# State updates over four row groups and four banks a call; attention products in alternating head halves

## What was changed

`outer` is called four times (after steps 7, 9, 11 and 13) and covers all four 32-row groups, one in each of banks 3, 4, 7 and 6. The counts that others wait for on `kv_ps` follow. In `scores` (streams) and `values` (prompt and streams) the loop over the two head halves becomes the innermost one, so that neighbouring products lie in different halves of the rows and columns (scores) or of the columns (values) of the array. In the streams' values the cached part of both key heads comes first, and the new part of both after it, under one start and one stop a half.

```diff
@@ -324,7 +324,7 @@
         GROUP_BANKS = ((7, 4), (5, 6))
         RANKS = {2: (3, 0), 0: (4, 0), 1: (4, 32)}
 
-        O_BANK, ST_BANK, M_BANK = (3, 4, 7), (5, 6), (5, 6, 5)
+        O_BANK, ST_BANK, M_BANK, S_BANK = (3, 4, 7), (5, 6), (5, 6, 5), (3, 4, 7, 6)
         STEPS = [(t, 4 * half + m) for half in range(2) for t in range(2) for m in range(4)]
 
         def slot_step(hf):
@@ -417,7 +417,7 @@
                     sp.dma_start(x[:, 0, :], A["x_prompt"][0, 0:P, :]).then_inc(x_in[0], 16)
                     sp.dma_start(x[:, 2, :], A["x_sample"].rearrange("b t d -> (b t) d")).then_inc(x_in[2], 16)
                 if i == 8:
-                    sp.wait_ge(kv_ps, 12)
+                    sp.wait_ge(kv_ps, 8)
                     sp.dma_start(x[:, 1, :], A["x_prompt"][0, P:2 * P, :]).then_inc(x_in[1], 16)
                 fetch_w(n, out_v[:, 4 * (i % 4):4 * (i % 4) + 4, c:c + QN], quad(w_slot(n)))
 
@@ -854,20 +854,20 @@
                 if s == 16:
                     pe.wait_ge(qs_sb, 1)
                     pe.wait_ge(past_sb, 4)
-                for u in range(2):
-                    out = bank[4 + u]
-                    r = slice(64 * u, 64 * u + 64)
-                    if s < 16:
-                        t, m = STEPS[s]
-                        nk = P * (t + 1)
-                        last = mm(out[:, 0:nk], zT[r, m, t * P:(t + 1) * P], kT2[r, m // 4, 0:nk], start=True, stop=True)
-                    else:
-                        b = s - 16
-                        for j in range(SWA_KV):
-                            q = q_s[r, b, j, :]
-                            mm(out[r, 144 * j:144 * j + 128], q, past_kT[r, b, j, :], start=True, stop=True)
-                            last = mm(out[r, 144 * j + 128:144 * j + 144], q, kT2[r, j, 256 + 16 * b:272 + 16 * b],
-                                      start=True, stop=True)
+                rows = (slice(0, 64), slice(64, 128))
+                if s < 16:
+                    t, m = STEPS[s]
+                    nk = P * (t + 1)
+                    for u, r in enumerate(rows):
+                        last = mm(bank[4 + u][:, 0:nk], zT[r, m, t * P:(t + 1) * P], kT2[r, m // 4, 0:nk], start=True, stop=True)
+                else:
+                    b = s - 16
+                    for j in range(SWA_KV):
+                        for u, r in enumerate(rows):
+                            mm(bank[4 + u][r, 144 * j:144 * j + 128], q_s[r, b, j, :], past_kT[r, b, j, :], start=True, stop=True)
+                        for u, r in enumerate(rows):
+                            last = mm(bank[4 + u][r, 144 * j + 128:144 * j + 144], q_s[r, b, j, :],
+                                      kT2[r, j, 256 + 16 * b:272 + 16 * b], start=True, stop=True)
                 last.then_inc(sc_ps, 1)
 
             def probs_T(s):
@@ -898,21 +898,25 @@
                 if s == 16:
                     pe.wait_ge(vnew_in, 16)
                 out = bank[4][:, 384:512]
-                for u in range(2):
-                    r = slice(64 * u, 64 * u + 64)
-                    if s < 16:
-                        t, m = STEPS[s]
-                        j = m // 4
-                        for kt in range(t + 1):
+                rows = (slice(0, 64), slice(64, 128))
+                if s < 16:
+                    t, m = STEPS[s]
+                    j = m // 4
+                    for kt in range(t + 1):
+                        for u, r in enumerate(rows):
                             last = mm(out[r, 0:P], kva[:, kt, 128 + 64 * j:192 + 64 * j],
                                       PT[:, s % 2, (2 * u + kt) * P:(2 * u + kt + 1) * P], start=(kt == 0), stop=(kt == t))
-                    else:
-                        b = s - 16
-                        for j in range(SWA_KV):
+                else:
+                    b = s - 16
+                    for j in range(SWA_KV):
+                        for u, r in enumerate(rows):
                             mm(out[r, 64 * j:64 * j + 64], cache_v[:, b, 64 * j:64 * j + 64],
-                               PT[:, s % 2, j * P + 64 * u:j * P + 64 * u + 64], start=True, stop=False)
+                               PT[:, s % 2, j * P + 64 * u:j * P + 64 * u + 64], start=(j == 0), stop=False, skip_group_check=True)
+                    for j in range(SWA_KV):
+                        for u, r in enumerate(rows):
                             last = mm(out[r, 64 * j:64 * j + 64], v_new[:, b, 64 * j:64 * j + 64],
-                                      PT[0:16, s % 2, 256 + j * P + 64 * u:256 + j * P + 64 * u + 64], start=False, stop=True)
+                                      PT[0:16, s % 2, 256 + j * P + 64 * u:256 + j * P + 64 * u + 64], start=False, stop=(j == 1),
+                                      skip_group_check=True)
                 last.then_inc(o_ps, 1)
 
             for n in range(20):
@@ -1044,17 +1048,18 @@
 
             def outer(n):
 
-                u, p, pair = n // 4, n // 2 % 2, n % 2
+                u, p = n // 2, n % 2
                 if n == 0:
                     pe.wait_ge(og_sb, 6)
                     pe.wait_ge(kk_sb, NT)
+                    pe.wait_ge(ogT_sb, 5)
                 else:
-                    pe.wait_ge(s_new, 4 + n)
+                    pe.wait_ge(s_new, 4 + 2 * n)
                 for hh in range(2):
                     h = 2 * p + hh
-                    for i in range(2):
-                        r = slice(64 * pair + 32 * i, 64 * pair + 32 * i + 32)
-                        last = mm(bank[3 + i][:, hh * DV:(hh + 1) * DV], kks[u][r, h * P:(h + 1) * P],
+                    for q in range(4):
+                        r = slice(32 * q, 32 * q + 32)
+                        last = mm(bank[S_BANK[q]][:, hh * DV:(hh + 1) * DV], kks[u][r, h * P:(h + 1) * P],
                                   vr[r, 0, 2, h * DV:(h + 1) * DV], start=True, stop=True)
                 last.then_inc(kv_ps, 1)
 
@@ -1134,8 +1139,8 @@
                     mixed_T(1, 1)
                 if i == 7:
                     mixed_T(2, 1)
-                if 8 <= i < 16:
-                    outer(i - 8)
+                if 7 <= i < 15 and i % 2:
+                    outer((i - 7) // 2)
 
             def last_block(t, k0, k1):
 
@@ -1929,7 +1934,7 @@
             def sample_states(n):
 
                 u, p, pair = n // 4, n // 2 % 2, n % 2
-                dve.wait_ge(kv_ps, 5 + n)
+                dve.wait_ge(kv_ps, 5 + n // 2)
                 dve.wait_ge(go_ps, 6)
                 for hh in range(2):
                     h = 2 * p + hh
@@ -1937,7 +1942,7 @@
                     for i in range(2):
                         q = 2 * pair + i
                         S = Sin[u][:, q, c]
-                        last = stt(S, S, dec[:, h, 16 + 2 * q + u:17 + 2 * q + u], bank[3 + i][:, hh * DV:(hh + 1) * DV],
+                        last = stt(S, S, dec[:, h, 16 + 2 * q + u:17 + 2 * q + u], bank[S_BANK[q]][:, hh * DV:(hh + 1) * DV],
                                    ALU.mult, ALU.add)
                 last.then_inc(s_new, 1)
 
```

## The computation

```python
# attention, sample: 8 streams, 16 new queries, 128 cached + 16 new keys, 2 key heads of 64 dims, 8 queries each
k = jnp.concatenate([k_past, k_new], axis=1)
v = jnp.concatenate([v_past, v_new], axis=1)
s = jnp.einsum('btjgd,bsjd->bjgts', q, k) * (SWA_HEAD_DIM ** -0.5)
p = softmax_with_sink(s, sink)
o = jnp.einsum('bjgts,bsjd->btjgd', p, v)
...
# gated linear attention, one block of 16 rows per stream: 4 heads, keys of 128, values of 256
s_new = (jnp.exp(b_last[:, 0])[..., None] * s
         + jnp.einsum('bshk,bshv->bhkv', k * jnp.exp(b_last - b), v))
...
x = x + gate1 * (concat(oa, rmsnorm(ob) * silu(r)) @ w_out)
x = x + gate2 * HierMoE(h)      # 32 experts, 2 per row
```

## Where the time went without the edit

| | before |
|---|---|
| median time (range of 3) | 1809.2 us (1808.55 to 1809.29) |
| profiled execution: its own time / span | 1807.56 us / 1806.0 us |
| PE busy, share of the span | 1694.2 us, 94% |
| DVE busy | 686.5 us, 38% |
| mean granted TensorE clock | 0.987 |
| chain that ended last | PE 78%, DMA 16%, DVE 4% |
| DMA engines, last half of the span | 99% busy, 425 to 429 GB/s |
| L1057 state updates, 64 records | 9.1 us busy, median 374 ns of one |
| L912 and L914 sample values, 64 records each | 10.5 and 10.4 us busy |
| L1019, 32-column products of 256, 64 records | 5.1 us busy |
| L907, prompt values, eight records of one step | 0.66 us |
| who waits for L1057 | DVE L1940 15.2 and 8.7 us |
| SyncE, 200 to 480 us | waited 223.3 us for PE L773 |

### Profiler output for the unedited kernel

The page is one execution under the profiler, slowest core; times in us unless marked ns, Lnnn a source line. Parts: engine busy times, 40 slices in busy tenths (PEclk is TensorE's granted clock), DMA queues, the critical chain, the costliest instruction groups (busy, mean ns, idle before and its releaser), DMA issues.

```text
span 1806.0 us, 23612 instructions
## 1 busy us (share of the span) xinstructions
PE 1694.2 (94%) x9621; PEld 856.2 (47%) x9621; DVE 686.5 (38%) x1355; ACT 191.7 (11%) x518; POOL 118.2 (7%) x263
## 2 busy tenths in 40 slices
PE   5999999999999999979999999999999999999993
PEld 2455454444455444456445544454445444544441
DVE  2012222225232230353543455345534553455376
ACT  3001111111211100111000000000000000000002
POOL 1031000000100130021000000000000000000000
PEclk9999999999999999989999999999999999999997
DMA  9998777665722586459999999999999999999981
GB/s 364 386 318 299 299 280 295 237 261 212 261 64 83 163 240 167 163 240 380 426 428 426 429 426 428 428 427 427 428 426 426 426 428 426 426 425 429 425 357 71
DMA packets 96632, 598.14 MB, mean 331 GB/s; under 512 B 12609, under 2 KB 14769, under 8 KB 61753
## 3 DMA queue, kind: packets, MB, share of 16 engines
q1 hardware_dynamic: 85106, 565.43, 77.1%
q0 software_dynamic: 11472, 31.95, 6.1%
HBM read 596.21 MB, written 11.62 MB: 337 GB/s over the span
## 4 chain that ended last, share of the span: by engine, by line
PE 78%; DMA 16%; DVE 4%; issue 1%; ACT 1%; SPq 0%; DVEq 0%; ACTq 0%; POOL 0%; POOLq 0%
PE bank L1256 18%; DMA ring<-in_w_expert_gate 14%; PE bank L1297 10%; PE bank L819 9%; PE bank L1281 8%; PE bank L1119 7%; PE bank L815 7%; PE bank L773 3%; PE bank L760 2%; PE bank L1146 2%; PE bank L739 2%; DMA ring<-in_w_ada 1%; PE bank L1239 1%; PE bank L764 1%; PE bank L1057 0%
## 5 line engine op out<-in xcount | busy, mean ns | idle before, releaser
L1256 PE MATMUL bank<-ring,zbuf 128*64 128x256 f32 x4096 | 471.7, 383 | 17.7 <-DMA ring<-in_w_expert_gate 16.9
L1256 PEld LDWEIGHTS bank<-ring,zbuf 128*64 128x64 f32 x4096 | 290.4, 137 | 238.1 <-issue 86.1
L1281 PE MATMUL bank<-ring,hbuf 128*64 128x512 f32 x1024 | 226.8, 595 | 24.0 <-ACT hbuf L1637 24.0
L1297 PE MATMUL bank<-zbuf,modr 64*128 64x512 f32 x768 | 193.0, 616 | 6.3 <-DVE stat L2267 3.3
L819 PE MATMUL bank<-ring,hbuf 128*128 128x512 f32 x384 | 174.2, 599 | 2.9 <-ACT xbuf L1416 2.6
L2199 DVE TENSOR_TENSOR hbuf<-bank,dbuf 128x512 f32<-128x512 f32 x192 | 123.5, 685 | 97.6 <-PE bank L1297 95.8
L1281 PEld LDWEIGHTS bank<-ring,hbuf 128*64 128x64 f32 x1024 | 72.8, 137 | 155.9 <-issue 150.2
L815 PE MATMUL bank<-hbuf,ring 128*128 128x384 f32 x384 | 133.8, 495 | 1.2 <-ACT zbuf L1412 0.8
L1119 PE MATMUL bank<-ring,zbuf 128*128 128x512 f32 x288 | 127.0, 596 | 3.1 <-DVE ring L1940 1.9
L2204 DVE TENSOR_TENSOR xbuf<-xbuf,hbuf 128x512 f32<-128x512 f32 x192 | 124.1, 688 | 3.3
L819 PEld LDWEIGHTS bank<-ring,hbuf 128*128 128x128 f32 x384 | 70.2, 190 | 83.6 <-issue 82.6
(11 more groups left out here) (395 smaller groups left out, 1207.7 us busy)
## 6 DMA issues: line engine op xcount, KB each, us to landing
ring<-in_w_expert_up SPq DMA_DIRECT2D x64, 2048.0 KB, 18.9
ring<-in_w_expert_gate SPq DMA_DIRECT2D x64, 2048.0 KB, 21.1
ring<-in_w_expert_down SPq DMA_DIRECT2D x64, 2048.0 KB, 18.9
ring<-in_w_ada SPq DMA_DIRECT2D x96, 1024.0 KB, 8.3
ring<-in_w_in SPq DMA_DIRECT2D x32, 1024.0 KB, 9.5
ring<-in_w_out SPq DMA_DIRECT2D x16, 1024.0 KB, 5.1
xbuf<-in_x_prompt SPq DMA_DIRECT2D x4, 1024.0 KB, 6.0
xbuf<-in_x_sample SPq DMA_DIRECT2D x2, 1024.0 KB, 8.2
```

The lines of the kernel that those rows point to most:

```text
L1256: last = mm(bank[2 + j // 4][64 * q:64 * q + 64, 0:256], xeT[u][:, k % 8, k // 8, :], w[:, kk_, 256 * q:256 * q + 256], start=(k == 0), st ...
L1281: last = mm(bank[5 + n][64 * q:64 * q + 64, :], hidT[u][:, k % 2, k // 2, :], unit(8 + k)[:, 1024 * q + QN * n:1024 * q + QN * n + QN], st ...
L1297: return mm(bank[b][:, :], hot[u][r, t * P:t * P + P], ysb[u][r, QN * (n % 2):QN * (n % 2) + QN], start=start, stop=stop)
```

## A guess before measuring

TensorE was taken to bound every stretch the change touches. Savings of 5.1 + 6.0 + 2.6 + 0.5 = 14 us at full overlap, less 2 for weight loads, gave 1797 us, range 1792 to 1803.

## Measured

Run time went down by 1.1%.

The change brings the median from 1808.88 to 1788.0 us (four runs each, 1787.35 to 1789.12 after): ratio 0.9885, 95% interval 0.9868 to 0.9903, 20.9 us less.

What follows compares the result with a forecast made beforehand.

Steps and rivals of the forecast that it cites:

- state updates: Projection stretch: four sixteen-record calls at 1.6 us replace eight at 1.2 us, and the 1.85 us wait goes; 5.1 us saved.
- streams' values, eight steps: Streams' attention values: alternating halves brings 0.128 us a record to about 0.08, 0.75 us saved a step, 6.0 us in all.
- streams' scores, eight steps: Streams' attention scores: alternating halves brings a step from 1.13 to about 0.8 us, 2.6 us saved over eight.
- prompt's values: Prompt's attention values: eight records in 0.67 us, already overlapping; alternation gives perhaps 0.5 us.
- taken off for weight loads: Deduction from the 14 us saved at full overlap: 2 us, for weight loads that set the pace.
- TensorE sets the pace in both stretches: Every stretch the change touches: TensorE hardly idles and weight transfers wait for it, so steps are priced from start to start.
- the shift reaches the end: Expert stage: its transfers start on semaphores of the output projection and the rows behind it, so earlier savings carry through.
- The step that failed: Streams' values: sixteen records in 2.05 us, 0.128 us each, serial in one column half; alternating should bring about 0.08.
- the wait that goes: Projection behind the last state-update call: the 1.85 us wait for VectorE goes, its work hidden behind two projection steps.

## Looking back

### Why the prediction had the direction and missed the size

The main cause of the 20.9 us is that the products of the eight running streams' attention values now stand in two blocks of one shape on TensorE's array a step, where two shapes took turns in eight blocks before: 0.76 us a step instead of 2.05. With those products grouped by shape and nothing else changed, the kernel took 1798.1 us against 1808.8, 10.7 us less; with the values loop put back into the changed kernel it took 1798.1 us, 10.1 us more than the changed one (timed in another job). The rest comes from the state updates (alone: 6.9 us) and the streams' scores (alone: 1.9 us, 2.9 by their steps in the trace).

| term | predicted | by the steps in the traces | timed by itself |
|---|---|---|---|
| streams' values, eight steps | 6.0 us | 7 x (2.05 - 0.76) + (2.05 - 1.00) = 10.1 us | 10.7 us |
| state updates | 5.1 us | 4 x 1.2 + 1.85 = 6.7 us | 6.9 us |
| streams' scores, eight steps | 2.6 us | 8 x 0.36 = 2.9 us | 1.9 us |
| prompt's values | 0.5 us | 0 | - |
| taken off for weight loads | 2 us | 0 | - |
| sum | 12.2 us | 19.7 us | 19.5 us |

- That TensorE sets the pace in both stretches (input and output projection) and that the shift reaches the end held. The first gate/up product of the experts started at 797.2 instead of 815.9 us, 18.7 earlier, the last 19.1 earlier, and the span is 19.1 shorter. Waits for expert weights hardly moved, 16.9 to 16.7 us. The spans differ by less than the medians, as the profiled execution after started worse: in its first 60 us the granted clock was 0.94 of the full 2.4 GHz on average, against 1.00 before, and the input projection reached its first prompt-wide product 2.2 us later (143.7 against 141.5 us), ahead of everything that the change touches.
- The step that failed: the sixteen records of a stream's values, 0.128 us each, were read as a serial pace within one column half, which alternation would bring to 0.08. They were no pace but an average over two quite different distances. In the starts of the single records, the two passes of one f32 product stand 0.107 us apart, and 0.15 us pass before the next product, which has another shape (128 rows by 64 columns, then 16 by 64). Eight blocks of 0.257 us are 2.05 us. Where the shape stays, further passes follow at 0.058 us and the second half runs beside the first. Two blocks of 0.38 us are the 0.76 us after (one step of the eight took 1.00 us, with TensorE idle for 0.17 us before the projection).
- Alternation was credited with it, and it was not needed. Grouped by shape with the half still outermost, the step took 0.77 us; alternating in four blocks, 1.05 us; in the old order with all products given one shape (the new part multiplied 128 rows of the cached values in place of 16 of the new ones), 0.90 us, and that kernel took 1801.4 us against 1808.8. So the pace within one half was not the cost, and the overlap of the halves did not need their alternation. Alternation does help where a block is short: it puts four records into the time of two (0.26 us a block either way). The Trainium skill, page "TensorEngine Tiling (Array Packing)", section "Key Properties", says that changing the tiling mode, and not merely the tile, drains TensorE. The traces agree for these two shapes: 0.15 us between starts at each change, against 0.058 us without one. Not every difference in the rows and columns of a record costs (see the transposes in the last section).
- A warning stood in the profile before: the prompt's values, of one shape and with the half outermost, took 0.59 us for eight records of 128 columns, 0.074 each, while the streams' took 0.128 for 64 columns. The prediction called the former already overlapping and still gave alternation 0.5 us there; their step stayed at 0.59 us.
- State updates: the wait that goes (1.85 us) was right. A call of sixteen records was estimated at 1.6 us, from 0.08 us a record of other products; it costs 1.2 us, as a call of eight did. The estimate's source was again a mean over blocks: the 32-column products' busy time divided by their number holds the starts and ends of each block, and 0.35 us of fixed cost was added on top. The call of eight was read the same way, as starts 0.108 us apart; in the trace they stand in pairs 7 ns apart, 0.32 us to the second pair and 0.22 us to each further one. With four row groups the same distances hold between groups of four, 7 ns apart within. The term was 1.6 us short.
- The 2 us taken off for weight loads had no row behind them and were not lost. In sum the forecast was short by 4.1 us for the streams' values, 1.6 for the state updates, 0.3 for the scores and these 2, and 0.5 too high for the prompt's values: 7.5 of the 9.0 us between 1797 and 1788. The remaining 1.5 us are smaller than the uncertainty of the measured gain (17.5 to 23.9 us).

### What to carry to other kernels

Before pricing small matmuls by records, look at the array shape in each row and at the distance from block to block. Where neighbours differ in their rows or columns on the array, compare the distance between their starts with that between alike neighbours: here each change between 128 by 64 and 16 by 64 cost about 0.15 us to the next start instead of 0.058, and a slow first pass (0.107 us), while one between 128 by 128 and 128 by 16 cost nothing. Where a change costs, put products of one shape together, and only then care which half or row group comes next. Products of one shape in four disjoint row groups and banks cost no more than in two here: sixteen records took the time of eight. A mean of busy time over count is a pace only if the records stand in one block.

### What the hardware showed that was not expected

- Matmuls did not start in program order. The timeline of the kernel before, in the middle of one stream's scores. The program order is, for each half and in it for each key head, two records of L868 (scores against the cached keys) and then two of L869 (against the new keys):

```profile
378.88 0.23 PE L869 MATMUL bank<-ring,xbuf 64*64 64x16 f32 x2
378.97 0.44 PE L868 MATMUL bank<-ring,xbuf 64*64 64x128 f32 x4
379.22 0.26 PE L869 MATMUL bank<-ring,xbuf 64*64 64x16 f32 x4
```

  All sixteen records of the step are in the trace, so of the four of L868 that stand together two belong to each half: the first half's second key head and the second half's first, starting 6 ns apart, and the latter 0.24 us ahead of the L869 product of the first half that precedes it in the program. The Trainium skill, page "TensorE: Matmul & The Clock Gate", section "The mechanism" (in the part on packing small matmuls), has matmuls start strictly in program order. Here the measurement decides: products on disjoint parts of the array overtook one another. Across the changes of shape within the streams' values none did.
- The overtaking does not reach far. With the streams' values in the old order and all of one shape the halves overlapped only in the middle of the step, 0.90 us; grouped by shape, with the half outermost in each group, the step took 0.77.
- A call of state updates with 8 records over two row groups and one with 16 over four have the same length, 1.13 and 1.15 us.
- A change in the columns used need not cost. Between the streams' steps of the kernel before, transposes of pieces 128 and 16 columns wide take turns:

```profile
373.37 0.27 PE L890 MATMUL bank<-ident,ring 128*16 128x128 f32 x1
373.48 0.27 PE L889 MATMUL bank<-ident,ring 128*128 128x128 f32 x1
373.59 0.27 PE L890 MATMUL bank<-ident,ring 128*16 128x128 f32 x1
373.79 0.33 PE L912 MATMUL bank<-dbuf,ring 128*64 128x64 f32 x2
```

  They start 0.11 us apart, as the prompt's transposes (L885) do, which are all 128 by 128 (0.109 us). The values' product of 128 by 64 behind them starts after 0.20 us. The trace doesn't show why the one difference costs and the other does not.
